# Rank-64 products of two gates interleaved across the row halves of TensorE, with the PSUM ring split in two

## What was changed

The three `a` matmuls of item n and the first two `w` matmuls of item n+1 are issued alternately in slot 0 (a0, w0, a1, w1, a2). Item n and n+1 have different directions, so the two kinds use different halves of the array's rows. Only the third `w` matmul stays in slot 3. The ring of four banks becomes two: banks 3 and 4 for `w` alone, banks 5 and 6 for `a`, spread and bonus. A matmul into a bank waits for the reader of the entry that was last in that bank, two places back in its own ring. The readers' order on ScalarE and VectorE is as before.

```diff
-    RINGS = 4
+    W_BANKS = 2
...
-    ring, read_by = [], {"rates": 0, "spread": 0}
-
-    def enter(kind, n):
+    issued, read_count = [], {}
+    counts = {"rates": 0, "spread": 0}
+
+    def read_next(reader, kind, n):
         for g in range(len(GROUPS)):
-            reader = "rates" if kind in ("w", "a") else "spread"
-            read_by[reader] += 1
-            ring.append((kind, n, g, reader, read_by[reader]))
-
-    enter("w", 0)
+            counts[reader] += 1
+            read_count[kind, n, g] = counts[reader]
+
+    issued += [("w", 0, g) for g in range(len(GROUPS))]
+    read_next("rates", "w", 0)
     for n in range(ITEMS):
         j, d = divmod(n, 2)
         if d == 0 and j:
-            enter("bonus", j - 1)
-        enter("a", n)
+            issued += [("bonus", j - 1, g) for g in range(len(GROUPS))]
+            read_next("spread", "bonus", j - 1)
+        for g in range(len(GROUPS)):
+            issued.append(("a", n, g))
+            if n + 1 < ITEMS and g < W_BANKS:
+                issued.append(("w", n + 1, g))
+        read_next("rates", "a", n)
         if d == 0:
-            enter("spread", j)
+            issued += [("spread", j, g) for g in range(len(GROUPS))]
+            read_next("spread", "spread", j)
         if n + 1 < ITEMS:
-            enter("w", n + 1)
-    enter("bonus", R_PAIRS - 1)
-    place = {entry[:3]: r for r, entry in enumerate(ring)}
-    ring_bank = lambda kind, n, g: p.psum[:, RING + place[kind, n, g] % RINGS, 0:GROUPS[g][1]]
+            issued += [("w", n + 1, g) for g in range(W_BANKS, len(GROUPS))]
+            read_next("rates", "w", n + 1)
+    issued += [("bonus", R_PAIRS - 1, g) for g in range(len(GROUPS))]
+    read_next("spread", "bonus", R_PAIRS - 1)
+    place, bank_of, freed_by, last_in = {}, {}, {}, {}
+    taken = {True: 0, False: 0}
+    for r, (kind, n, g) in enumerate(issued):
+        entry, of_w = (kind, n, g), kind == "w"
+        place[entry] = r
+        bank_of[entry] = RING + taken[of_w] % W_BANKS + (0 if of_w else W_BANKS)
+        taken[of_w] += 1
+        freed_by[entry] = last_in.get(bank_of[entry])
+        last_in[bank_of[entry]] = entry
+    ring_bank = lambda kind, n, g: p.psum[:, bank_of[kind, n, g], 0:GROUPS[g][1]]
...
                 def free_bank(kind, n, g):
-                    r = place[kind, n, g]
-                    if r >= RINGS:
-                        _, _, _, reader, count = ring[r - RINGS]
-                        pe.wait_ge(sig["rates_read" if reader == "rates" else "spread_read"], count)
+                    old = freed_by[kind, n, g]
+                    if old:
+                        pe.wait_ge(sig["rates_read" if old[0] in ("w", "a") else "spread_read"], read_count[old])
                     return ring_bank(kind, n, g)
 
-                def lora(kind, n):
+                def lora(kind, n, g):
                     j, d = divmod(n, 2)
                     which, part = int(kind == "a"), slice(64 * d, 64 * d + 64)
-                    for g, (at, width) in enumerate(GROUPS):
-                        nc.tensor.matmul(free_bank(kind, n, g), up[part, which, j * P:(j + 1) * P], down[part, which, at:at + width],
-                                         start=True, stop=True).then_inc(sig["ring_ready"], 1)
+                    at, width = GROUPS[g]
+                    nc.tensor.matmul(free_bank(kind, n, g), up[part, which, j * P:(j + 1) * P], down[part, which, at:at + width],
+                                     start=True, stop=True).then_inc(sig["ring_ready"], 1)
...
                     if item and i == 0:
-                        lora("a", n)
+                        for g in range(len(GROUPS)):
+                            lora("a", n, g)
+                            if n + 1 < ITEMS and g < W_BANKS:
+                                lora("w", n + 1, g)
                         if d == 0:
                             turn_inverse(j)
                     if item and i == 1 and d == 0:
                         spread_inverse(j)
                     if i == 3 and n + 1 < ITEMS:
-                        lora("w", n + 1)
+                        for g in range(W_BANKS, len(GROUPS)):
+                            lora("w", n + 1, g)
```

More of the change, by code:

```diff
@@ L1362, in _ @@
                 pe.wait_ge(sig["up_loaded"], 32)
-                lora("w", 0)
+                for g in range(len(GROUPS)):
+                    lora("w", 0, g)
                 sum_squares(0)
@@ L1488, in _ @@
                     if i == 0 and d == 0 and 1 <= j <= R_PAIRS:
-                        pool.wait_ge(sig["spread_read"], ring[place["bonus", j - 1, 2]][4])
+                        pool.wait_ge(sig["spread_read"], read_count["bonus", j - 1, 2])
                         nc.gpsimd.dma_start(bonus_dram[j - 1], rate[:, 1, :]).then_inc(bonus_stored, 16)
@@ L1531, in sum_logs @@
                     order = slice(None) if n % 2 == 0 else slice(None, None, -1)
-                    dve.wait_ge(sig["rates_read"], ring[place["w", n, 2]][4])
+                    dve.wait_ge(sig["rates_read"], read_count["w", n, 2])
                     then(nc.vector.tensor_tensor_scan(decay[:, order], carry_on[:, :], log_w[:, order], 0.0, ALU.mult, ALU.add))
@@ L1542, in multiply_bonus @@
                         nc.vector.tensor_tensor(group(rate[:, 1, :], g), ring_bank("bonus", j, g), group(v(j), g), ALU.mult).then_inc(sig["spread_read"], 1)
-                    dve.wait_ge(sig["spread_read"], ring[place["bonus", j, 2]][4])
+                    dve.wait_ge(sig["spread_read"], read_count["bonus", j, 2])
                 def subtract_own(n):
@@ L1553, in normalize_keys @@
                         nc.vector.tensor_tensor(a, a, ring_bank("spread", j, g), ALU.mult).then_inc(sig["spread_read"], 1)
-                    dve.wait_ge(sig["spread_read"], ring[place["spread", j, 2]][4])
+                    dve.wait_ge(sig["spread_read"], read_count["spread", j, 2])
                 nc.vector.tensor_scalar(stat[:, 0], sums[:, :, :], 1.0 / P, EPS, ALU.mult, ALU.add).then_inc(sig["means_ready"], 1)
@@ L1575, in _ @@
                             normalize_keys(j)
-                        dve.wait_ge(sig["rates_read"], ring[place["a", n, 2]][4])
+                        dve.wait_ge(sig["rates_read"], read_count["a", n, 2])
                         then(nc.vector.tensor_tensor(product[:, :], kk[:, j % 2, :], rate[:, d, :], ALU.mult))
```

## The computation

```python
def even_prep(h, p):
    ...
    kk = to_heads(kr * p['r_k_k'], RWKV_HEADS)
    kk = kk / jnp.maximum(jnp.sqrt(jnp.sum(kk * kk, axis=-1, keepdims=True)), 1e-12)
    wd = jnp.tanh(wd.astype(f32)).reshape(B, L, 2, RWKV_DECAY_LORA)
    w_raw = p['r_w0'] + jnp.einsum('bldr,drc->bldc', wd, p['r_w_up'])
    decay = jnp.exp(-jnp.exp(-jax.nn.softplus(-w_raw) - 0.5))
    ad = ad.astype(f32).reshape(B, L, 2, RWKV_ICLR_LORA)
    a = jax.nn.sigmoid(p['r_a0'] + jnp.einsum('bldr,drc->bldc', ad, p['r_a_up']))
    kt = kr[:, :, None] * (1.0 + (a - 1.0) * p['r_k_a'])
    ...
    coef = jnp.einsum('blhn,bldhn,hn->blh', r.reshape(B, L, RWKV_HEADS, RWKV_HEAD_DIM),
                      kt.reshape(B, L, 2, RWKV_HEADS, RWKV_HEAD_DIM), p['r_r_k'])
    bonus = (coef[..., None] * v.reshape(B, L, RWKV_HEADS, RWKV_HEAD_DIM)).reshape(B, L, RWKV_WIDTH)
```

## Baseline

| | before |
|---|---|
| median of 3 runs | 2558.19 us (2553.77 to 2562.53) |
| profiled execution, time | 2559.09 us |
| profiled execution, span | 2556.9 us |
| TensorE busy | 2367.2 us (93% of the span) |
| VectorE busy | 1430.6 us (56%) |
| ScalarE busy | 782.9 us (31%) |
| granted TensorE clock, mean | 0.965 of full speed |

### One profiled run, no edit

One profiled execution on the slowest core, in us unless ns is written; L12 is line 12 of the kernel. 1 busy time (PEld: TensorE's weight loads), 2 busy tenths in 40 slices (PEclk: granted clock), 3 DMA queues, 4 the chain that ended last, 5 costly groups with the idle time before them and its releaser, 6 DMA issues. The chain is left out here.

```text
span 2556.9 us, 51405 instructions
## 1 busy us (share of the span) xinstructions
PE 2367.2 (93%) x22580; PEld 1456.7 (57%) x22580; DVE 1430.6 (56%) x2322; ACT 782.9 (31%) x1442; POOL 242.2 (9%) x271
## 2 busy tenths in 40 slices
PE   4999999999999958999998998999898999999798
PEld 2454456666544437878884453444685675756443
DVE  5221245553367747877885444554494777788404
ACT  3111222224355633333332221101102345454301
POOL 0000000000011221111110113331100000000100
PEclk8999999999989989999999998999999999999899
DMA  6300122121156572132105422110231100000313
GB/s 260 125 11 7 42 75 73 60 77 64 36 150 178 140 192 81 62 135 103 56 26 195 141 87 65 50 46 28 83 120 60 35 22 23 26 18 10 136 62 115
DMA packets 120299, 209.18 MB, mean 82 GB/s; under 512 B 7381, under 2 KB 81749, under 8 KB 116494
## 3 DMA queue, kind: packets, MB, share of 16 engines
q1 hardware_dynamic: 105790, 152.79, 18.1%
q0 software_dynamic: 14288, 53.12, 7.2%
HBM read 155.35 MB, written 50.53 MB: 81 GB/s over the span
## 5 line engine op out<-in xcount | busy, mean ns | idle before, releaser
L805 PE MATMUL psum<-arena,shared 128*128 128x512 f32 (+1 forms) x864 | 328.1, 524 | 2.0 <-PEq L1169 2.0
L2788 PE MATMUL psum<-arena,second_shared 128*128 128x512 f32 (+1 forms) x640 | 294.4, 577 | 10.8 <-PEq L3563 6.4
L805 PEld LDWEIGHTS psum<-arena,shared 128*128 128x128 f32 x864 | 156.7, 191 | 108.9 <-issue 102.0
L1300 PE MATMUL psum<-shared,arena 128*128 128x512 f32 x320 | 150.0, 618 | 0.0
L2189 PE MATMUL psum<-shared,fin_mix 128*128 128x512 f32 x320 | 141.7, 595 | 3.0 <-POOL fin_mix L2322 3.0
L2788 PEld LDWEIGHTS psum<-arena,second_shared 128*128 128x128 f32 x640 | 109.5, 195 | 60.2 <-issue 52.6
L3043 DVE COPY_PREDICATED g_pairs<-g_masks,psum 128x512 f32<-128x512 uint8 x128 | 93.3, 729 | 38.5 <-PE psum L2817 37.9
L1300 PEld LDWEIGHTS psum<-shared,arena 128*128 128x128 f32 x320 | 60.3, 196 | 73.3 <-issue 72.8
L1883 ACT COPY r_half<-psum 128x512 f32<-128x512 f32 x100 | 58.4, 584 | 141.3 <-PE psum L1816 140.7
L2189 PEld LDWEIGHTS psum<-shared,fin_mix 128*128 128x128 f32 x320 | 59.2, 190 | 73.9 <-issue 70.4
L1989 DVE COPY_PREDICATED r_inv<-shared,psum 128x512 f32<-128x512 uint32 x100 | 73.1, 731 | 33.1 <-PE psum L1825 32.5
(11 more groups left out here) (443 smaller groups left out, 4310.3 us busy)
## 6 DMA issues: line engine op xcount, KB each, us to landing
arena<-scratch_operands SPq DMA_DIRECT2D x40, 512.0 KB, 3.8
shared<-in_l_w_in SPq DMA_DIRECT2D x22, 512.0 KB, 3.9
scratch_spill<-shared POOLq DMA_DIRECT2D x16, 640.0 KB, 3.2
scratch_operands<-arena POOLq DMA_DIRECT2D x16, 640.0 KB, 7.9
scratch_operands<-arena POOLq DMA_DIRECT2D x32, 320.0 KB, 10.8
second_shared<-in_l_w_in SPq DMA_DIRECT2D x20, 512.0 KB, 3.9
mod_weight<-in_l_mod_w SPq DMA_DIRECT2D x8, 1024.0 KB, 11.5
t_matrix<-in_transform SPq DMA_DIRECT2D x8, 1024.0 KB, 4.8
```

Of the source, the lines that this page charges most:

```text
L805: last = nc.tensor.matmul(p.psum[:, FILL + f % BANKS, 0:width], weight[:, q % PIECES, k, :], hT[:, k, at:at + width], start=(k == 0), stop ...
L1300: last = nc.tensor.matmul(p.psum[:, PROJECT + u % 2, :], hT[:, k, t * P:(t + 1) * P], weight[:, job, k, :], start=(k == 0), stop=(k == KT ...
L2788: last = nc.tensor.matmul(bank[:, 0:width], w[:, kk, :], hT[:, kk, first:first + width], start=(kk == 0), stop=(kk == KT - 1))
```

## Measured

Run time went up by 0.74%.

The change made the kernel slower. It takes 2575.66 us (median of 4 runs, 2569.89 to 2576.38) against 2558.13 us (2553.77 to 2562.53): 17.5 us more, a ratio of 1.0074 with a 95% interval of 1.0055 to 1.0093. The profiled execution has a span of 2574.2 us, 17.3 us more than before.

A forecast was written before the change was run, and what follows sets the result against it. TensorE was taken to bound the stage. Losses of 4.2 us (item 5), 2.4 (`a` waits) and 2.7 (bonus), with about 0 for the rest, gave 9 us slower, taken as 7: 2565 us, range 2555 to 2574.

The forecast's parts named there:

- TensorE's time goes straight into the end: In the changed stage TensorE is the bound, so time it loses or gains shows fully in the kernel's time.
- the gain of the overlap: Slot 0: neighbouring matmuls on different row halves overlap and two hide, saving 1.3 us per item, 9 us at most.
- item 5: Slot 3 of item 5: third `w` matmul waits for ScalarE's late read of the first; TensorE loses 4.2 us.
- the `a` waits of slot 0: Items 5 and 7: a2 waits for ScalarE's read of a0 behind a table load, about 1.2 us each.
- the bonus: Third bonus matmul waits for VectorE's read of the first: 0.7 to 1.1 us in each of three items, 2.7 in sum.
- no wait before the first slot: The sum held no term for a wait in item 0's `w` block ahead of the slots.
- about zero in the other six items: Slot 3 outside item 5: waits of 0 to 2 us for `w` use up the overlap's saving, net about zero.
- a wait costs only its own length: Whole stage: waits were counted by their length alone, with no term for a lower clock afterwards.
- later waits shrink because TensorE is late: A delayed TensorE finds the readers further ahead next time, so 9 us slower was taken as 7.

## Review

### Why the prediction was wrong

The prediction was 2565 us, 7 us slower, with 2574 us as the upper end; the kernel took 2575.66 us, 17.5 us slower. (The stage works through 8 items; TensorE forms `a` of an item in its slot 0, together with the first two of the three `w` matmuls of the next item, and the third in slot 3.)

**The main cause.** A ring of two banks for three `w` matmuls makes TensorE, which bounds this stage, wait for ScalarE to read the first of the three. TensorE stood idle for 15.1 us on those reads, and the projection matmuls, which the change does not touch, took 7.2 us longer (157.2 us against 150.0), with stretches at a lower granted clock. Overlapped row halves gave 6.6 us back, and the other waits and small terms of either sign add about 1 us, which makes the stage's 16.8 us. Moving only the third `w` matmul one slot later took the kernel from 2575.66 to 2559.65 us (ratio to the kernel before 1.0018 in place of 1.0074); giving `w` a third bank for items 0 to 4 alone took it to 2562.13 us (1.0024). With the two rings kept and the interleaving taken back it stayed at 2576.25 us (1.0075), so the interleaving is not what costs.

**Right: TensorE's time goes straight into the end.** The stage grew by 16.8 us on TensorE and the span by 17.3 us. In the four other kernels the change of the stage's length and the change of the median agree within 4 us, which is less than the executions of one kernel differ among themselves.

**Right: the gain of the overlap.** I put it at 1.3 us per item, 9 us at most. A block of a0, w0, a1, w1, a2 (the three `a` matmuls with two of `w` between them) took 2.41 us, as long as the three matmuls of before. In the kernel with the third `w` matmul moved one slot later the rank-64 passes were busy for 33.7 us against 43.0, 9.3 us less; in the changed kernel, where some of them ran at the low clock behind a wait, it was 6.6 us less. The Trainium skill, TensorE: Matmul & The Clock Gate, section "The mechanism", says that each 32x32 tile of the array can hold weights of its own and compute on an output of its own, so that matmuls at different tile positions overlap. This trace agrees: 2.41 us for five matmuls on alternating halves, as for three on one half.

**Right: item 5 and the `a` waits of slot 0.** I expected TensorE to lose 4.2 us in slot 3 of item 5. From block end to block end it lost 4.7 us (the block ended at 862.74 us before and at 876.51 us after, and the two kernels already stood 9.1 us apart ahead of it); 0.95 us of that is the low clock of the matmul behind the wait. Where a table load stands before ScalarE's read, in items 5 and 7, the third `a` matmul waited 1.04 us each, where I had 1.2.

**Right in size, in part by luck: the bonus.** I had 2.7 us for the three waits on VectorE's read of the first bonus matmul; the three bonus blocks, with the `a` block behind each, cost 0.4, 1.2 and 1.2 us. The size depends on when TensorE arrives: with a third bank for `w`, where it came earlier, these waits were 4.2 us in place of 1.0.

**Wrong: no wait before the first slot.** The sum began with item 0 in the slots. The three `w` matmuls of item 0 stand ahead of them and share the two banks too. ScalarE first scales and squares the keys and loads a table, so TensorE waited 4.92 us there, and what follows the block began 3.2 us late (710.01 against 706.29 us, less the 0.5 us by which the stage began later).

**Held: about zero in the other six items.** The waits there were 1.89, 0.71, 1.89 and 0.71 us in items 1 to 4 and none in items 0 and 6 (item 7 has no `w` to issue). From block end to block end this cost 1.3, -0.5, 0.7 and -0.5 us, and items 0 and 6 gained 1.3 us each: 1.6 us gained. What the step left out came behind the waits.

**Wrong: a wait costs only its own length.** This is the largest miss; the sum had nothing for the clock. After the wait of 1.89 us in item 1 eight projection passes took 6.43 us against 3.70 us before. The granted clock over 753 to 768 us was 0.77, and 1.00 over the same stretch of the kernel before. After the wait of 4.96 us in item 5 the clock over 866 to 882 us was 0.79. The 7.2 us that the projection lost are a net figure: 6.2 us stand right behind the waits of items 1, 3 and 5, 1.7 us in eight passes 10 us behind the wait of item 1 (5.38 us against 3.68), 3.2 us in two stretches elsewhere (7.11 and 6.92 us against 5.42, at 900.54 and 922.09 us), and two slow stretches of the kernel before are gone, worth 3.9 us. In one execution of each kernel with fewer such waits the projection took 149.9 to 152.1 us. So the loss went when the waits went, but what in a wait brings the clock down stays open.

**Wrong for item 5: later waits shrink because TensorE is late.** I took 2 us off the sum for that. The wait in item 5 was 4.96 us although TensorE came 9.1 us later than before, and 4.97 us in the kernel with the third bank, where no wait for `w` stood ahead of it. ScalarE starts that item's work on TensorE's `a`: its table load began 7.8 us later than before (855.67 against 847.89 us) and its read of `w` 8.5 us later (873.98 against 865.47 us). Where TensorE fell behind only after that start, the wait did shrink: with the interleaving taken back, 1.7 us lost in slot 0 of item 5 came off it. The waits of the bonus were also shorter where TensorE was late, 1.0 us against 4.2.

The sum as it should have been, by the ends of blocks: -1.6 us for slot 3 of the six items, 4.7 for item 5, 3.2 before item 0, 2.8 for the bonus, 2.8 for the `a` blocks of items 5 and 7, and 7.2 for the projection come to 19.1 us, less 1.1 us that the overlap saved in slot 0 of item 0 at the low clock and 1.5 us of shorter waits at the end of the stage (0.65 us in place of 0.30 and 1.82 us): 16.5 us, beside 16.8 measured.

### What to carry to other kernels

When a ring of PSUM banks is split by kind, count the matmuls of one block against the banks of its own ring: a block longer than its ring ties TensorE to the reader within the block, however long before it the other banks were free. Look up in the trace when the reader gets to the first entry, not when the last one is needed, and do that for the block ahead of the loop too. Put work that needs no bank of that ring between the last entry that fits and the one that doesn't: here 3.4 us of projection passes recovered 14 to 16 us. Then look at the other ring again: time won on TensorE makes it reach the next reader sooner.

### What the runs showed that I had not expected

Waits of TensorE much shorter than 5 us could have a slow stretch behind them. After the wait of 4.96 us the granted clock fell to 0.52 of full speed over 875 to 881 us, that is almost all at the lower of its two levels (1.2 and 2.4 GHz). Both waits of 1.89 us had slow passes behind them, the two of 0.71 us had none, and of the two of 1.04 us one had. But the length of the wait does not decide it. With the third `w` matmul moved and `w` given a third bank, waits of 2.00 and 1.91 us ahead of the bonus had no slow pass behind them. And a slow stretch can come without a wait: before the change eight passes took 5.38 us at 868.86 us, after a run of twenty 2-column passes, and with the third `w` matmul one slot later the same happened at 763.56 and 815.50 us.

```profile
868.86 5.38 PE L1300 MATMUL psum<-shared,arena 128*128 128x512 f32 x8
```

The load on the DMA engines does not decide it either: before the change the clock was 1.00 over 759 to 774 us with the DMA share at 1.01, and after it 0.72 over 900 to 906 us with the share at 0.14.

So the clock term can't be read off one wait. What these runs show is its sum over the stage, one execution each: 7.2 us with 15.1 us of waits on `w`, 5.9 us with 10.6 us, 2.1 us with 7.1 us, 0.6 us with 5.0 us, and -0.1 us with 1.1 us. With every wait inside the stage counted the order breaks: two kernels with 15.7 and 15.5 us of waits lost 5.9 and 0.6 us.
